# A gated recurrence's diagonal and neighbour scores: from TensorE to GpSimd

**Profile.** How to read it: one execution, slowest core, us unless ns; L and a number is a source line. 1 busy time by engine, 2 the same in 40 slices (tenths; PEclk the granted TensorE clock), 3 DMA queues, 4 the chain that set the end, 5 groups by cost and what they waited for, 6 DMA issues and landing times.

```text
span 954.2 us, 12826 instructions
## 1 busy us (share of the span) xinstructions
PE 946.0 (99%) x5052; PEld 817.8 (86%) x5052; DVE 702.2 (74%) x953; ACT 542.2 (57%) x733; POOL 52.6 (6%) x31
## 2 busy tenths in 40 slices
PE   9999999999999999999999999999999999999997
PEld 8898888888888889978888888888888888888886
DVE  6999556687888868996687888869546888755464
ACT  7855563765554557665765554558445657535433
POOL 0000000000000001030000000000000000003000
PEclk9999999999999999999999999999999999999999
DMA  9954436467767764434567777873765444566511
GB/s 328 311 182 136 173 133 195 136 223 260 246 225 243 253 213 164 146 133 137 194 223 260 244 226 244 289 211 126 232 213 180 150 160 148 165 217 237 203 45 45
DMA packets 122863, 187.26 MB, mean 196 GB/s; under 512 B 5331, under 2 KB 88756, under 8 KB 122804
## 3 DMA queue, kind: packets, MB, share of 16 engines
q1 hardware_dynamic: 122368, 186.05, 59.5%
q10 hardware_dynamic: 436, 0.40, 0.1%
HBM read 185.37 MB, written 1.06 MB: 195 GB/s over the span
## 4 chain that ended last, share of the span: by engine, by line
PE 95%; DVE 3%; ACT 1%; issue 0%; ACTq 0%
PE bank L692 93%; DVE arena L1232 1%; DVE wl L1226 1%; PE bank L941 1%; PE bank L1026 0%; ACT arena L1872 0%; DVE arena L1229 0%; DVE arena L1226 0%; PE bank L1105 0%; ACT L1872 0%; ACT wh L1877 0%; PE bank L893 0%; PE bank L752 0%; PE bank L950 0%; ACT sd L1872 0%
## 5 line engine op out<-in xcount | busy, mean ns | idle before, releaser
L1226 DVE TENSOR_TENSOR wl<-raw,wh 128x2048 fp32r<-128x2048 f32 (+1 forms) x157 | 359.6, 2293 | 128.9 <-ACT wh L1877 101.9
L1877 ACT CAST wh<-raw 128x2048 fp32r<-128x2048 f32 x155 | 294.9, 1912 | 125.6 <-PE bank L692 123.6
L692 PE MATMUL bank<-hx,wh 128*128 128x512 f32 (+1 forms) x1280 | 282.3, 360 | 0.1
L692 PEld LDWEIGHTS bank<-hx,wh 128*128 128x128 f32 x1280 | 224.0, 189 | 34.2 <-issue 0.7
L692 PE MATMUL bank<-wh,hx 128*128 128x512 f32 x560 | 179.7, 394 | 0.8 <-ACT hx L1872 0.5
L692 PE MATMUL bank<-hx,wl 128*128 128x256 f32 x1088 | 163.9, 284 | 0.0
L692 PE MATMUL bank<-wh,yh 128*128 128x512 f32 (+1 forms) x420 | 163.1, 388 | 0.0
L692 PE MATMUL bank<-wh,yl 128*128 128x512 f32 (+1 forms) x420 | 162.6, 387 | 0.0
L692 PE MATMUL bank<-wl,yh 128*128 128x512 f32 (+1 forms) x420 | 162.6, 387 | 0.0
L692 PEld LDWEIGHTS bank<-hx,wl 128*128 128x128 f32 x1088 | 146.7, 191 | 2.4
L692 PEld LDWEIGHTS bank<-wh,hx 128*128 128x128 f32 x560 | 104.8, 188 | 23.3 <-issue 1.6
(11 more groups left out here) (202 smaller groups left out, 711.9 us busy)
## 6 DMA issues: line engine op xcount, KB each, us to landing
raw<-in_mlp_w SPq DMA_DIRECT2D x64, 1024.0 KB, 5.3
raw<-in_w_in SPq DMA_DIRECT2D x40, 1024.0 KB, 5.1
raw<-in_ev_w_in SPq DMA_DIRECT2D x19, 1024.0 KB, 5.6
raw<-in_w_ada SPq DMA_DIRECT2D x12, 1024.0 KB, 5.1
raw<-in_od_w_in SPq DMA_DIRECT2D x12, 1024.0 KB, 5.2
raw<-in_ev_w_out SPq DMA_DIRECT2D x6, 1024.0 KB, 4.9
raw<-in_od_w_out SPq DMA_DIRECT2D x4, 1024.0 KB, 4.9
raw<-in_w_o_conv SPq DMA_DIRECT2D x4, 1024.0 KB, 5.0
```

What stands on the lines that cost most here:

```text
L692: return eng.matmul(o, l, r, start=start, stop=stop, skip_group_check=True)
L1226: return eng.tensor_tensor(o, x, y, op)
L1877: eng.copy(part(wh, u), part(raw, u)).then_inc(S["hi"], 1)
```

**Old kernel.**

| | before |
|---|---|
| time, median of 3 | 955.12 us (955.1 to 955.36) |
| the profiled execution: time, span | 956.03 us, 954.2 us |
| TensorE busy (share of the span) | 946.0 us (99%) |
| VectorE | 702.2 us (74%) |
| ScalarE | 542.2 us (57%) |
| GpSimd | 52.6 us (6%) |
| granted TensorE clock, mean | 0.999 |
| chain that ended last | TensorE 95%, VectorE 3%, ScalarE 1% |
| TensorE busy in 30 to 130 us | 100 us of 100 |
| VectorE busy in 30:50, 50:70, 70:90, 90:110, 110:130 us | 18.11, 17.79, 18.55, 18.25, 3.16 us |

**Reference program.**

```python
hq, hf, hi, hgate, rq, rk, rv, rgate = jnp.split(h @ w_in, splits, axis=-1)
f = lb + (1.0 - lb) * jax.nn.sigmoid(hf)
# per chunk of 64 tokens and head, with k = 1 - f, lf = log(f), q = silu(hq):
bcum = jnp.cumsum(lf, axis=2)
diff = bcum[:, :, :, None, :] - bcum[:, :, None, :, :]
decay = jnp.exp(jnp.where(mask[:, :, None], diff, -jnp.inf))
scores = jnp.einsum('bhtd,bhsd,bhtsd->bhts', qc, kc, decay)
out = jnp.einsum('bhts,bhsv->bhtv', scores, vc) + (what earlier chunks left in the state)
```

**Patch.** The level of neighbours (m = 1) and the two diagonal items leave TensorE and the chain of levels; seven items are left, and the product between chunks follows the sixth level. GpSimd multiplies queries by keys (diagonal), and queries by the keys before them and by f (neighbours), column by column, and sums the products over the 128 partitions with `partition_all_reduce`; VectorE picks the sums into the score matrix with the same masks. The scan that overwrites f waits for GpSimd's first product, and ScalarE's copy of the second `rgate` unit for the picks, since the sums lie where it writes.

```diff
-        items = [(0, lv) for lv in range(7)] + [(0, 7), (1, 7), (0, 8)]
+        levels = 7
+        own_in, own_sum = view(9216, 1024), view(10240, 1024)
+        next_in, next_sum = wf[:, 1536:2048], view(9216, 512)
...
-        ITEM_UNITS = [at("hi", 1) + n for n, c in enumerate((1, 1, 0, 1, 0, 1, 1, 1, 1, 2, 1)) for _ in range(c)]
+        ITEM_UNITS = [at("hi", 1) + n for n, c in enumerate((1, 1, 0, 1, 0, 1, 1, 1, 1)) for _ in range(c)]
...
-            def level_scores(i):
-                half, lv = items[i]
-                dst = PS[2 + i % 2]
-                if i >= 2:
-                    eng.wait_ge(S["pred"], i - 1)
+            def level_scores(lv):
+
+                dst, z = PS[2 + lv % 2], z_at(lv)
+                if lv >= 2:
+                    eng.wait_ge(S["pred"], lv - 1)
                 eng.wait_ge(S["z"], lv + 1)
-                z = z_at(lv)
-                if lv == 7:
-                    for h in range(2):
-                        q, k = g_qk[:, 2 * half + h, 0, :], g_qk[:, 2 * half + h, 1, :]
-                        mm(dst[:, 2 * h * P:(2 * h + 1) * P], k[:, 0:P], q[:, 0:P], True, True)
-                        m = mm(dst[:, (2 * h + 1) * P:(2 * h + 2) * P], z[:, 2 * half + h, 0:P], q[:, P:2 * P], True, True)
-                else:
-                    for h in range(HEADS):
-                        m = mm(dst[:, h * P:(h + 1) * P], z[:, h, 0:P], z[:, h, P:2 * P], True, True)
+                for h in range(HEADS):
+                    m = mm(dst[:, h * P:(h + 1) * P], z[:, h, 0:P], z[:, h, P:2 * P], True, True)
                 m.then_inc(S["smm"], 1)
 
             def gated_out():
-                eng.wait_ge(S["pred"], len(items))
+                eng.wait_ge(S["pred"], levels + 3)
...
             def level_decays(lv):
 
-                if lv == 7:
-                    return
...
-                m = LEVELS[lv] if lv < 7 else 128
+                m = LEVELS[lv] if lv < 6 else 128
...
-                if lv == 7:
-                    tensor(z[:, :, 0:P], k[:, :, back]).then_inc(S["z"], 1)
-                    return
...
+            def row_picks():
+
+                for half in range(2):
+                    eng.wait_ge(S["own_sum"], half + 1)
+                    eng.wait_ge(S["pred"], levels + half)
                     eng.copy_predicated(
                         wf[:, half * 512:(half + 1) * 512].rearrange("p (n t) -> p n t", n=2),
                         masks[:, 7:9, :].rearrange("p l t -> p (l t)").unsqueeze(1).broadcast_to([P, 2, SEQ]),
...
+                        own_sum[:, half * 512:(half + 1) * 512].rearrange("p (n t) -> p n t", n=2)).then_inc(S["pred"], 1)
+                eng.wait_ge(S["next_sum"], 1)
+                eng.wait_ge(S["pred"], levels + 2)
+                pick_level(1, 6, next_sum)
...
+                if u == ITEM_UNITS[-1] + 1:
+                    row_picks()
...
                     eng.wait_ge(S["d_tables"], 16)
+                    eng.wait_ge(S["next_key"], 1)
                     for h in range(HEADS):
                         c = slice(h * SEQ, (h + 1) * SEQ)
                         m = eng.tensor_tensor_scan(g_b[:, c], reset, g_lf[:, c], 0.0, ALU.mult, ALU.add)
...
                     if role == "rgate" and i == 1:
                         eng.wait_ge(S["d_u"], 16)
+                        eng.wait_ge(S["pred"], levels + 3)
...
                 eng.tensor_copy(h_back[:, part, :, :], h[:, :, 2 * P - 1:P - 1:-1].bitcast(F32)).then_inc(S["h_back"], 1)
+            q, k = g_qk[:, :, 0, :], g_qk[:, :, 1, :]
+            eng.wait_ge(S["k_hg"], 1)
+            following = next_in.rearrange("p (h n) -> p h n", h=HEADS)
+            f = g_b.rearrange("p (h t) -> p h t", h=HEADS)
+            eng.tensor_tensor(following, k[:, :, 0:SEQ:2], f[:, :, 1:SEQ:2], ALU.mult).then_inc(S["next_key"], 1)
+            wait_evac(eng, at("hq", 1))
+            eng.wait_ge(S["next_key"], 1)
+            eng.tensor_tensor(following, following, q[:, :, 1:SEQ:2], ALU.mult).then_inc(S["next_key"], 1)
+            eng.tensor_tensor(own_in.rearrange("p (h t) -> p h t", h=HEADS), q, k, ALU.mult).then_inc(S["own_in"], 1)
+            eng.wait_ge(S["own_in"], 1)
+            eng.wait_ge(S["d_u"], 16)
+            for half in range(2):
+                c = slice(512 * half, 512 * half + 512)
+                eng.partition_all_reduce(own_sum[:, c], own_in[:, c], P, bass.bass_isa.ReduceOp.add).then_inc(S["own_sum"], 1)
+            eng.wait_ge(S["next_key"], 2)
+            eng.wait_ge(S["own_sum"], 1)
+            eng.partition_all_reduce(next_sum, next_in, P, bass.bass_isa.ReduceOp.add).then_inc(S["next_sum"], 1)
```

More of the change, by code:

```diff
@@ L340, in build @@
             "up_half up_low up_sum x_row x_hsq x_hb d_x0 d_x1 d_rows d_small d_tables d_causal d_wg d_u d_bias d_out d_grow d_gate piece fin_c "
-            "const d_masks masks cols colsT step_dve lo_ada mod x_ssq x_sd x_rs den_fold den_sum x_own x_w x_n x_t ada_sum h_back hh hl hpart wk hturn "
+            "const d_masks masks cols colsT step_dve lo_ada mod x_ssq x_sd x_rs den_fold den_sum x_own x_w x_n x_t ada_sum h_back next_key next_sum own_in own_sum hh hl hpart wk hturn "
             "ysq yb ysd yh yl_pool yl_dve yl6 acc mturn "
@@ L417, in mod_total @@
             return view(4608 + UCOLS * (i % 2), UCOLS)
-        ITEM_UNITS = [at("hi", 1) + n for n, c in enumerate((1, 1, 0, 1, 0, 1, 1, 1, 1, 2, 1)) for _ in range(c)]
[L420 to L424, removed]
-        def levels_of(u):
[L428 to L436, removed]
+        ITEM_UNITS = [at("hi", 1) + n for n, c in enumerate((1, 1, 0, 1, 0, 1, 1, 1, 1)) for _ in range(c)]
+        assert len(ITEM_UNITS) == levels
+        def levels_of(u):
+            return [lv for lv in range(levels) if ITEM_UNITS[lv] == u]
         def z_at(lv):
@@ L1169, in _ @@
                     small_turn()
-                for j in items_of(u):
-                    level_scores(j)
+                for lv in levels_of(u):
+                    level_scores(lv)
                 if u == at("rv"):
@@ L1427, in level_decays @@
             def level_decays(lv):
-                if lv == 7:
-                    return
-                d = decays_to(lv)
-                if d > 2:
-                    eng.wait_ge(S["z"], d - 2)
-                m = LEVELS[lv] if lv < 7 else 128
+                if lv >= 2:
+                    eng.wait_ge(S["z"], lv - 1)
+                m = LEVELS[lv] if lv < 6 else 128
                 b = g_b.rearrange("p (n w) -> p n w", w=2 * m)
-                e = decay[(d - 1) % 2].rearrange("p (n w) -> p n w", w=2 * m)
+                e = decay[lv % 2].rearrange("p (n w) -> p n w", w=2 * m)
                 n = 512 // m
@@ L1460, in level_queries @@
                 if lv > 1:
-                    eng.wait_ge(S["smm"], items_to(lv - 1))
-                if lv == 7:
-                    tensor(z[:, :, 0:P], k[:, :, back]).then_inc(S["z"], 1)
-                    return
[L1465 to L1468, removed]
+                    eng.wait_ge(S["smm"], lv - 1)
+                eng.wait_ge(S["e"], lv + 1)
+                m = LEVELS[lv] if lv < 6 else 128
+                e = decay[lv % 2].rearrange("p (h t) -> p h t", h=HEADS)
                 def pairs(x):
                     return x.rearrange("p h (n w) -> p h n w", w=2 * m)
-                if lv == 8:
+                if lv == 6:
                     tt(z[:, :, 0:P], k[:, :, 0:P], e[:, :, 0:P], ALU.mult)
@@ L1483, in level_queries, with pick_level, level_pick @@
                 last.then_inc(S["z"], 1)
[L1485 to L1489, removed]
+            def pick_level(m, n_mask, scores):
+                eng.copy_predicated(
+                    wf[:, 0:1024].rearrange("p (h n w) -> p h n w", h=HEADS, w=2 * m)[:, :, :, m:2 * m],
+                    masks[:, n_mask, :].rearrange("p (n w) -> p n w", w=m).unsqueeze(1).broadcast_to([P, HEADS, P // m, m]),
+                    scores.rearrange("p (h n w) -> p h n w", h=HEADS, w=m)).then_inc(S["pred"], 1)
+            def level_pick(lv):
+                eng.wait_ge(S["smm"], lv + 1)
+                if lv == 0:
                     eng.wait_ge(S["masks"], 1)
[L1491 to L1494, removed]
+                else:
+                    eng.wait_ge(S["pred"], lv)
+                ps = PS[2 + lv % 2][:, :]
+                if lv == 6:
                     tensor(wf[:, 1024:1536], ps).then_inc(S["pred"], 1)
-                elif lv == 7:
+                else:
+                    pick_level(LEVELS[lv], lv, ps)
+            def row_picks():
+                for half in range(2):
+                    eng.wait_ge(S["own_sum"], half + 1)
+                    eng.wait_ge(S["pred"], levels + half)
                     eng.copy_predicated(
@@ L1579, in before @@
             def before(u):
-                for j in items_of(u - 1):
-                    level_pick(j)
+                for lv in levels_of(u - 1):
+                    level_pick(lv)
```

(4 more changed lines are left out.)

**Estimate beforehand.** TensorE was taken to set the pace, busy in every microsecond between 30 and 130 us at full clock. 955.1 less 2.6 us leaving TensorE gave 952.5 us, between 951.6 and 954.3.

**After the run.** The kernel needs nearly the same time, 0.36% more.

The changed kernel takes 958.39 us (median of 5, 958.04 to 959.77) against 955.26 us before: 1.0036 of it, 95% interval 1.0025 to 1.0048. It is slower by 3.1 us. The profiled execution took 958.3 us, its span is 956.4 us.

What follows compares the result with a forecast made beforehand.

Steps and rivals of the forecast that it cites:

- What leaves TensorE: In TensorE's unbroken row of products, the neighbour level (0.81 us) and two diagonal items (1.78 us) come off the end: 2.6 us.
- VectorE's scan, which now waits for GpSimd's first product: Scan begun at 32.27 us may begin 1 to 2 us later; 0.73 us idle and gaps near 53 us absorb it.
- How long GpSimd takes: From about 31 us, three products and three sums take some 19 us together; even with waits, done by 65 us.
- works up to three weight units ahead, so a short delay of it need not reach TensorE: VectorE, nearly full up to 110 us, has a lead of up to three weight units that can shield TensorE from short delays.
- The way to the other side: GpSimd's memory accesses slow VectorE between 31 and 60 us beyond its lead; TensorE idles 5 us, 957.5 us; slower: chance 0.09.
- VectorE's load: In the stretch where the change acts, VectorE is busy 18.1 to 18.6 us of each 20 up to 110 us.

**Why the prediction was wrong.**

Forecast were 952.5 us, 2.6 us less than before; the kernel took 958.39 us, 3.1 us more than the 955.26 us of before.

**The main cause.** GpSimd's second and third product and its three sums over partitions run between 36 and 64 us and hold up VectorE there; VectorE makes the operands of the scan's levels (the decayed keys and queries whose products are the scores) only about 1 us before TensorE wants them; so TensorE waits 2.48 us ahead of the first level's products and 1.28 us ahead of the third's, and its granted clock falls behind the first wait, which costs another 1.7 us. The number that shows it: with GpSimd's first product kept and its later work left out, the kernel took 952.58 us and TensorE had no such wait; and with all of that work kept, but started at 89.5 us in place of 36, it took 952.72 us. From 952.58 us, 2.48 + 1.28 + 1.7 gives 958.0, and 958.39 was measured.

**What leaves TensorE: right.** 2.6 us were read from the timeline of the products (0.81 for a level of four, 1.78 for the two diagonal items). With GpSimd's later work left out the gain was 955.29 - 952.58 = 2.7 us. As TensorE runs without gaps there, what leaves it came off the end.

**VectorE's scan, which now waits for GpSimd's first product: right.** It waits 0.67 us, and VectorE's gap of 0.73 us behind the scan takes it. In the run with that product alone the wait was still there (0.66 us) and TensorE didn't idle.

**How long GpSimd takes: too short, and not what mattered.** About 19 us of work, done by 65 us, were forecast. It took 23.7 us (the sum of its six spans) and was done at 63.92, long before VectorE wanted the sums near 105 us. What the forecast left out is that GpSimd, too, can take longer beside a busy VectorE: its second product, put at 1.7 us, took 3.09, its product of 1024 columns, estimated at 3.4 us, took 4.44 (2.57 where the same work was started at 89.5 us), and the three sums, put at 3.9 each, span 14.65 us together.

**The step that failed: VectorE "works up to three weight units ahead, so a short delay of it need not reach TensorE".** That is the lead of the weight splits, and the sum of the forecast held nothing for the time that GpSimd takes from VectorE, which measured 6.9 us. TensorE waited for something else that VectorE makes: the decayed keys and queries of a level. They are made during the very unit after which TensorE multiplies them. Before, they were ready at 44.79 and 64.18 us for the first and third level and wanted at 46.12 and 65.17, so their lead was 1.3 and 1.0 us; with GpSimd's later work left out it was 0.7 and 1.0. After, VectorE had them ready at 47.79 and 69.78 us, 3.0 and 5.6 us later than before. The forecast checked GpSimd's work against the time at which its results are wanted, and not against the time that VectorE can lose while GpSimd works.

**The way to the other side was named, and given too little.** "GpSimd's reads and writes of the same memory slow VectorE between 31 and 60 us by more than its lead", at 957.5 us, is what happened, with a chance of 0.09 for a slower kernel. That its number came within 1 us is partly luck: it held 5 us of idle time, and the runs showed 3.8 us of idle time and 1.7 us of lost clock. GpSimd's two kinds of work were run apart: with the three sums left out the kernel took 954.84 us (a wait of 2.34 us ahead of the first level only), with the second and third product left out 955.17 us (2.12 us ahead of the third only). Each alone eats most of the 2.7 us that TensorE gains.

**VectorE's load was misread, without effect.** The forecast has it at 18.1 to 18.6 us of each 20 up to 110 us; between 50 and 70 us it was 17.79.

**The clock was not thought of.** All the stretches of before show the full clock, so the price of a wait was taken as its length. Behind the wait of 2.48 us the granted clock was 0.62 over 4 us. The Trainium skill has this on its page "TensorE: Matmul & The Clock Gate", Part 1: the engine's clock has two levels, and a lack of activity takes it to the lower one. The trace agrees, with 0.50 between 50 and 52 us (1.2 GHz).

**How VectorE is held up.** The copy that prepares the first level took 2.61 us where it takes 0.41 undisturbed; it ended 0.28 us after GpSimd's product of 1024 columns, which had started 2.1 us before it. An addition with one operand in PSUM kept its 0.69 us beside GpSimd's sums, and its neighbour with both operands in SBUF went from 0.68 to 1.90 us. But an addition and three products with both operands in SBUF kept their 0.69 and 1.35 us beside the same sums, and over the 14.65 us that the three sums span VectorE lost 4.1 us. The Trainium skill says on the page "SBUF — State Buffer", section "SBUF: two separate sides", that VectorE and GpSimd share one pair of ports as an exclusive lock: whichever starts first keeps it for its whole instruction, and VectorE needs it where it reads two SBUF operands or runs a two-port mode. The trace agrees with the lock for the copy, and with the exception for the PSUM operand; a lock held through the whole span of the sums it does not show. That the port itself is what is waited for, no record shows.

**What to carry to other kernels.**

Before work goes to an idle GpSimd, look at VectorE in the stretch where it will run: VectorE instructions with two SBUF operands, and copies within SBUF, can be held up while GpSimd works; not each was here, and VectorE lost 6.9 us in all beside about 22 us of GpSimd work. Then ask, for each thing that VectorE makes for the limiting engine, how long before its use it is ready; the shortest of these leads counts, not that of the weight stream. Where results are wanted late, start GpSimd late: the same change with the work moved by some 50 us has the whole gain (952.72 us), though VectorE lost about as much there (7.2 us).

**What the runs showed of the hardware that was not expected.**

- A wait of 2.1 to 2.5 us of TensorE was followed by a fall of the granted clock worth 1.7 us in each profiled execution that had one; the wait of 1.28 us was not. With GpSimd's second and third product left out, three of ten executions took 956.7 to 956.8 us with a mean clock of 0.996, the others 954.9 to 955.4 with 0.998 or 0.999, which fits a fall in some executions only; all five of the changed kernel had 0.996 or 0.997.
- GpSimd stood 5.9 us between its last product and its first sum over partitions, waiting for nothing that the profile shows (5.6 us where the same work was started at 89.5 us). The Trainium skill, "GPSIMD Engine Reference", section 2.1, gives about 6 us for the code load of a first call; the trace agrees with the size.
